# Modulation columns moved behind a projection, and one weighing on VectorE cut into four parts, in a two-layer mixer and MoE trunk

## The diff under test

On TensorE the projection of cb goes ahead of the columns of pieces 4 to 8. Of these, 4, 5 and 6 now come between that projection and `diff_turn(1)`, 7 between `diff_turn(1)` and `diff_values(1)`, and 8 goes to pieces 9 and 10, behind the gate row; it goes to bank 6 instead of bank 2. On VectorE the weighing of piece 9 is cut into chunks 0, 1 to 2, 3 to 6, and 7, which stand ahead of the copy of GV1, ahead of the row maxima, ahead of the combination, and behind it. Piece 10 is weighed ahead of the wait for the first columns instead of behind it. The sums of `more_mod` follow the new grouping.

```diff
@@ TensorE
                 diff_values(0)
                 diff_scores(1)
 
+                project(CB)
+
+                def columns_of(*ks):
+                    for k in ks:
+                        pe.wait_ge(A["ada_used"], weighed(k))
+                        last = ada_columns(k, *((2, 4 * (k - 4)) if k < 8 else (6, 4 * (k - 8))))
+                    return last
+
                 pe.wait_ge(A["yT_act"], 1)
-                for k in range(4, 9):
-                    pe.wait_ge(A["ada_used"], weighed(k))
-                    last = ada_columns(k, 2, 4 * (k - 4))
-                last.then_inc(A["mod_mm"], 1)
-                project(CB)
+                columns_of(4, 5, 6)
                 diff_turn(1)
+                columns_of(7).then_inc(A["mod_mm"], 1)
                 diff_values(1)
...
                 last.then_inc(A["grow_mm"], 1)
 
-                for k in (9, 10):
-                    pe.wait_ge(A["ada_used"], weighed(k))
-                    ada_columns(k, 6, 4 * (k - 9))
+                columns_of(8, 9, 10)
...
-                pe.wait_ge(A["ada_used"], weighed(11))
-                ada_columns(11, 6, 8).then_inc(A["mod_mm"], 1)
+                columns_of(11).then_inc(A["mod_mm"], 1)
                 y_turn(3, g_r, 4)
@@ VectorE
-            def weigh_ada(k):
+            def weigh_ada(k, chunks=range(DC)):
 
                 arrived(dve, "ada", k)
                 n = PIECE
                 s, dst = slot_of("ada", k), ada_sum(k)[:, 0:n]
-                link(ts(dst, ring[:, s, 0, 0:n], c_col[:, 0:1], None, ALU.mult))
-                for c in range(1, DC):
-                    ins = stt(dst, ring[:, s, c, 0:n], c_col[:, c:c + 1], dst, ALU.mult, ALU.add)
+                for c in chunks:
+                    if c == 0:
+                        ins = ts(dst, ring[:, s, 0, 0:n], c_col[:, 0:1], None, ALU.mult)
+                    else:
+                        ins = stt(dst, ring[:, s, c, 0:n], c_col[:, c:c + 1], dst, ALU.mult, ALU.add)
                     if c < DC - 1:
                         link(ins)
-                ins.then_inc(A["ada_used"], 1)
+                    else:
+                        ins.then_inc(A["ada_used"], 1)
...
                 weigh_ada(8)
+                weigh_ada(9, range(0, 1))
                 out_of(GV1)
+                weigh_ada(9, range(1, 3))
                 diff_max(1)
-                weigh_ada(9)
+                weigh_ada(9, range(3, 7))
                 diff_combine(1)
+                weigh_ada(9, range(7, 8))
 
                 dve.wait_ge(A["a_ready"], 4)
                 link(nc.vector.memset(g_att, 0.0))
 
+                weigh_ada(10)
                 dve.wait_ge(A["mod_mm"], 2)
-                more_mod(slice(2 * DC, 3 * DC + 12), PS[:, 2, 0:20])
-                weigh_ada(10)
+                more_mod(slice(2 * DC, 4 * DC), PS[:, 2, 0:16])
...
                 dve.wait_ge(A["mod_mm"], 3)
-                more_mod(slice(3 * DC + 12, NMOD), PS[:, 6, 0:12])
+                more_mod(slice(4 * DC, NMOD), PS[:, 6, 0:16])
```

## What the kernel has to compute

```python
c_act = jax.nn.silu(c)
for l in range(DEPTH):
    mod = c_act @ w_ada[l] + b_ada[l]
    sh1, sc1, g1, sh2, sc2, g2 = [m[:, None, :] for m in jnp.split(mod, 6, axis=-1)]
    u = x * (1.0 + sc1) + sh1
    y = hybrid_mixer(u, w_in[l], w_out[l], ...)
    x = layer_norm(ALPHA * x + (1.0 + g1) * y, ln1_g[l], ln1_b[l])
    u = x * (1.0 + sc2) + sh2
    y = moe(u, router_w, router_bias, w_gate[l], w_up[l], w_down[l])
    x = layer_norm(ALPHA * x + (1.0 + g2) * y, ln2_g[l], ln2_b[l])

# in hybrid_mixer, u is (1, 256, 1024), 4 heads of 64:
(mq, mk, mv, mo, mi, mf, cb, cc, ch, dq, dk, dv, gq, gk, gv, gr, ga) = jnp.split(u @ w_in, split_points, axis=-1)
y_b = cb * causal_short_conv(cc * ch, conv_w, conv_b)
y_c = diff_attention(dq, dk, dv, lam, ...)         # softmax(q1 k1) - lam * softmax(q2 k2), causal, times v
o_d = gla_chunkwise(gq, gk, gv, log_a)             # gated linear attention
return jnp.concatenate([y_a, y_b, y_c, y_d], axis=-1) @ w_out
```

## The kernel as it stood

| | before |
|---|---|
| median of 3 executions | 1037.6 us (1037.39 to 1043.94) |
| profiled execution | 1039.07 us |
| its span in the profile | 1037.3 us |
| TensorE (PE) busy | 974.7 us, 94% |
| VectorE (DVE) busy | 800.2 us, 77% |
| ScalarE (ACT) busy | 553.1 us, 53% |
| mean granted TensorE clock | 0.974 |
| chain that ended last | PE 83%, DVE 10%, ACT 2%, DMA 2% |

### Profiler output for the unedited kernel

How to read it: one execution, slowest core, us unless ns; L and a number is a source line. 1 busy time by engine, 2 the same in 40 slices (tenths; PEclk the granted TensorE clock), 3 DMA queues, 4 the chain that set the end, 5 groups by cost and what they waited for, 6 DMA issues and landing times.

```text
span 1037.3 us, 11536 instructions
## 1 busy us (share of the span) xinstructions
PE 974.7 (94%) x4590; PEld 749.8 (72%) x4590; DVE 800.2 (77%) x983; ACT 553.1 (53%) x564; POOL 3.7 (0%) x21
## 2 busy tenths in 40 slices
PE   4899999989999999999889999998999999999993
PEld 1657778567888878888656586856788888788872
DVE  1257878678888998988565597767798899899875
ACT  1324322286776777777413252234677777677751
POOL 1000000000000000000000000000000000000000
PEclk9999989999999999999999998999999999999997
DMA  9986863417999999999798596532599999999941
GB/s 336 386 310 245 310 237 110 163 61 278 395 354 332 368 355 340 385 397 366 260 345 328 200 333 245 196 122 82 166 387 356 350 347 374 337 370 394 372 154 42
DMA packets 132171, 297.88 MB, mean 287 GB/s; under 512 B 4496, under 2 KB 5136, under 8 KB 132112
## 3 DMA queue, kind: packets, MB, share of 16 engines
q1 hardware_dynamic: 130672, 292.74, 77.8%
q10 hardware_dynamic: 1440, 4.33, 1.2%
HBM read 296.01 MB, written 1.05 MB: 286 GB/s over the span
## 4 chain that ended last, share of the span: by engine, by line
PE 83%; DVE 10%; ACT 2%; DMA 2%; issue 2%; SPq 1%; ACTq 0%; DVEq 0%
PE PS L842 15%; PE PS L844 15%; PE PS L843 15%; PE PS L572 10%; PE PS L577 8%; PE PS L765 5%; DVE w_split L1690 4%; PE PS L495 3%; PE PS L509 2%; DMA ring<-in 2%; PE PS L836 1%; PE PS L582 1%; PE PS L732 1%; ACT w_split L1218 1%; PE PS L931 1%
## 5 line engine op out<-in xcount | busy, mean ns | idle before, releaser
L1690 DVE TENSOR_TENSOR w_split<-raw,w_split 128x2048 fp32r<-128x2048 f32 x192 | 436.9, 2289 | 68.7 <-ACT w_split L1218 57.6
L1218 ACT ACTIVATE w_split<-raw 128x2048 fp32r<-128x2048 f32 x188 | 359.3, 1916 | 67.5 <-PE PS L844 67.5
L842 PE MATMUL PS<-w_split,gathered 128*128 128x512 f32 x504 | 200.0, 397 | 0.3 <-DVE w_split L1690 0.3
L844 PE MATMUL PS<-w_split,gathered 128*128 128x512 f32 x504 | 197.9, 393 | 0.0
L843 PE MATMUL PS<-w_split,gathered 128*128 128x512 f32 x504 | 197.6, 392 | 0.0
L844 PEld LDWEIGHTS PS<-w_split,gathered 128*128 128x128 f32 x504 | 95.4, 189 | 20.3
L842 PEld LDWEIGHTS PS<-w_split,gathered 128*128 128x128 f32 x504 | 95.4, 189 | 19.6 <-issue 0.5
L843 PEld LDWEIGHTS PS<-w_split,gathered 128*128 128x128 f32 x504 | 95.5, 190 | 19.2
L572 PE MATMUL PS<-uT,ring 128*128 128x256 f32 x448 | 107.4, 401 | 0.0
L842 PE MATMUL PS<-w_split,hidT_hi 128*128 128x512 f32 x256 | 101.6, 397 | 3.6 <-DVE hidT_lo L1794 2.8
L572 PEld LDWEIGHTS PS<-uT,ring 128*128 128x128 f32 x448 | 89.5, 202 | 15.5 <-issue 1.9
(11 more groups left out here) (315 smaller groups left out, 984.8 us busy)
## 6 DMA issues: line engine op xcount, KB each, us to landing
raw<-in SPq DMA_DIRECT2D x192, 1024.0 KB, 7.6
ring<-in SPq DMA_DIRECT2D x42, 2048.0 KB, 11.2
ln_g<-in ACTq DMA_DIRECT2D x4, 512.0 KB, 5.0
ln_b<-in ACTq DMA_DIRECT2D x4, 512.0 KB, 6.8
x<-in SPq DMA_DIRECT2D x1, 1024.0 KB, 16.9
out<-x SPq DMA_DIRECT2D x4, 256.0 KB, 2.0
wa_t<-in SPq DMA_DIRECT2D x2, 256.0 KB, 13.5
cols_t<-in SPq DMA_DIRECT2D x2, 172.0 KB, 12.6
```

What stands on the lines that cost most here:

```text
L842: mm(bank, hi, high(slot)[:, cols], start=first, stop=False)
L844: return mm(bank, lo, high(slot)[:, cols], start=False, stop=final)
L1218: f(high(s), raw[:, n % 6, :], ACT.Copy).then_inc(B[f"hi_ready{s}"], 1)
L1690: tt(low(s), raw[:, n % 6, :], high(s).bitcast(F32), ALU.subtract).then_inc(B[f"lo_ready{s}"], 1)
```

## Measured

Slower: a run takes 0.86% more time than it did.

The changed kernel takes 1050.25 us (median of 14 executions, 1046.73 to 1055.24). Beside it the kernel before took 1041.88 us (14 executions, 1037.39 to 1046.76). The ratio is 1.0086, with a 95% interval of 1.0069 to 1.0104: slower by about 9 us. Both kernels spread over some 9 us from one execution to the next, so single times say little and the ratio is what counts. The profiled execution has a span of 1045.0 us, 7.7 us more than that of before, and a mean granted TensorE clock of 0.963 instead of 0.974.

A forecast was written before the change was run, and what follows sets the result against it. TensorE was taken to bound this part of each layer. Gains of up to 3.3 and 4.8 us, less 1 us per layer, left about 6 us, so 1031.5 us; half a microsecond for the clock made 1032 us, range 1028 to 1040.

The forecast's parts named there:

- Step one: Columns of pieces 4 to 8: the clock falls there and cb pays about 2.8 us (layer 0), 2.4 us (layer 1).
- Step two: TensorE, cb moved ahead of the columns: gives back up to 3.3 us in layer 0 and 4.8 us in layer 1.
- half a microsecond: Allowance, in the likeliest case, for the low clock only moving to other TensorE work: 1031.5 us becomes 1032 us.
- Step three: Turn and values kept a granted clock of 1.00, so small products alone do not lower it; with the columns they may.
- Step four: VectorE, piece 9 weighed in parts: the turned scores are ready some 2.8 us earlier.
- Step five: TensorE waits slightly for masked GLA scores, and piece 8's columns precede the output product: 1 us per layer off for both.
- The way to the other side: Clock falls at the columns, stays 0.50 through GLA's small products: 5 us or more lost per layer against 3 gained, about 1042 us.

## Looking back

### Why the prediction was wrong

The forecast was 1032 us, in a range of 1028 to 1040; the changed kernel took 1050.25 us, against 1041.88 us for the kernel before.

- **The main cause.** The single-column products that sum the modulation pieces (the columns) bring TensorE's granted clock from 1.00 to 0.50 (2.4 to 1.2 GHz). The change moved them from ahead of a dense projection, cb, to ahead of a long run of short products: the turned scores, the values of the attention and the GLA scores. There the clock stayed low: from about 151 to 168 us in layer 0 and from about 659 to 676 us in layer 1. The GLA scores took 10.14 us instead of 5.83, the values 2.80 and 2.75 us instead of 1.55, cc 8.31 and 9.38 us instead of 7.13, and in layer 0 the output product 12.24 us instead of 10.55. When those same products were given 64 columns each and nothing else of the changed kernel was altered, the clock held at 1.00 and the kernel took 1032.1 us, 0.9905 of the kernel before (0.9874 to 0.9936), where the change itself stands at 1.0086. With 64 columns for pieces 4 to 7 alone, those around the turned scores, it took 1034.04 us (0.994).

- **Step one, "the clock falls during the columns and the projection pays": right.** With cb ahead of the columns it took 7.17 us in both layers, down from 9.92 and 9.57.

- **Step two, "moving the projection gives back up to 3.3 and 4.8 us": this step failed.** It counted the low clock as a cost of the cb projection, and took it as removed once cb had moved away. But its source is the columns, and they stayed. For a low clock among the new neighbours the sum allowed half a microsecond in all, and this is the term that was mis-sized. The stretch from the scores of the attention's second half to the last part of the output product went from 51.1 and 52.8 us to 56.5 and 55.1 us. With 64 columns in each product it took 47.9 us in both layers, 3.2 and 4.9 us less than before. So the 3.3 and 4.8 us were sized well for a clock that holds, and the error is the clock: some 8.6 and 7.2 us, nearly 16 us in place of half of one.

- **Step three, "the turn and the values kept a clock of 1.00, so small products alone do not bring it down": too strong.** It was read from one stretch of the kernel before, 658 to 661 us, a few us behind a clock that had come back up during a projection. With 64 columns in the old order, TensorE waited 0.83 and 0.90 us around the turned scores, and the clock fell among the same small products: the GLA scores took 10.14 us in both layers of the profiled execution, the slowest of ten. Over all ten that kernel stood at 1.0011 of the kernel before. With the four-part weighing added, which leaves one wait of 0.90 us, it fell in one layer and not in the other. Whether the waits or the short products bring it down is not shown.

- **Step four, VectorE has the turned scores some 2.8 us earlier: right in kind, 2.3 us in size.** With TensorE's part of the change alone TensorE waited 2.73 us for them in each layer; with VectorE's part beside it, 0.45. The rest went to a wait of VectorE, 0.45 us for the exponentials of ScalarE. By itself VectorE's part made no difference (1.0, from 0.997 to 1.0029), because in the old order TensorE came to the scores later than VectorE had them.

- **Step five, 1 us per layer off for a wait for the masked GLA scores and for the columns of piece 8: not seen.** At the full clock, with 64 columns in each product, that wait was 0.18 us, and the stretch gained 3.2 and 4.9 us with it counted.

- **The way to the other side** that the prediction named was exactly this: the clock falls at the moved columns and stays down through the GLA products, to 1042 us. It named the mechanism but held it unlikely, and priced it too low. It counted 5 us or more lost per layer, where the changed kernel against the same kernel with 64 columns shows 8.6 and 7.2. The doubling takes in everything up to the next dense product: 1.25 us in the values, 4.3 in the GLA scores, 1.2 and 2.2 in cc, and 1.7 in the output product of layer 0. Besides, the kernel before itself came out at 1041.88 us over 14 executions, 4 us above the median of its first three, and the forecast was set from those three.

The profile could have told. In the kernel before, the clock fell in both layers among the columns, with TensorE busy without a gap, and it rose again only inside a projection. Two stretches of its layer 0, with the columns from 140.79 to 145.86 us (start and end, length, busy time of TensorE first, the granted clock third from the end):

```profile
138.80:144.00 5.20, 5.20 (x56) 4.80 (x55) 3.36 (x5) 0.38 (x1) 0.00 (x0) 1.00 0.97 345
144.00:146.00 2.00, 2.00 (x14) 2.00 (x13) 1.90 (x5) 1.65 (x9) 0.00 (x0) 0.66 1.05 388
```

TensorE: Matmul & The Clock Gate of the Trainium skill says, in Part 1: The HAM clock gate, that the default is the throttled state and that activity releases it. The traces agree with that: every low stretch between the attention and the output product ended in a projection or in the output product, and none in the short products. The same section says that the monitor does not start anew with the kernel, so that the same kernel can meet its changes of clock at other places from run to run. That would fit the kernel with the old order, 64 columns and the four-part weighing, where one layer had the fall and one had not (9.53 and 5.83 us for the same GLA scores); no run here tests it by itself.

### What to carry to other kernels

A lowered TensorE clock belongs to the work that lowers it, not to the work that is seen running slowly. Moving the slow victim away only hands the bill to whatever stands behind the source next, and a long run of short products pays more than a dense projection, since the clock did not come back during them here. Treat the source: here 64 moving columns in place of one cost 0.05 us in sixteen records and were worth 18 us on the changed kernel. Then measure again, for the source may not be the only one: the same 64 columns in the kernel before were worth nothing (1.0011, from 0.9982 to 1.0039), and only with the four-part weighing beside them came a gain (0.9951).

### What the runs showed of the hardware that was not expected

- A TensorE with no idle time can lose its clock. In the kernel before it was busy 5.20 of 5.20 us at a clock of 1.00, most of it with single-column products, and then 2.00 of 2.00 us at a mean of 0.66. Nor does a full busy share bring the clock back: in the changed kernel it was busy 4.00 of 4.00 us and 5.00 of 5.00 us at 0.50.
- Not every group of single-column products lowers the clock. Ahead of the output product of the changed kernel, 24 such records were followed by 12.24 us in layer 0 and by 10.55 us, the time at the full clock, in layer 1.
- A product with 64 moving columns takes hardly longer than one with a single column, both behind a 128x128 weight load in fp32: 1.89 against 1.84 us for 16 records.
- Once down, the clock stayed down through some 13 us of short products (values, GLA scores) that can run at 1.00 when it is up: with 64 columns in the changed order they ran at 1.00 and took 1.55 and 5.83 us.
- Waits of 0.83 and 0.90 us among short products were followed by the fall with no single-column product near, and with the wait of 0.90 us alone the same instructions saw the fall in one layer and not in the other.
